# The conformer's norm and gate moved one round sooner, and the output tiles reordered to A, C, scan

## The edit

The taps of the conformer go at 25 a round in place of 22. The mean is taken behind the second chunk of round six (it was behind the first of round seven), the variance behind the third chunk of round six; reciprocal and scaling end round six on VectorE, and silu, gate and the split of y_c into halves fall in round seven. The gate tiles `cz` and `z0` change places. The output tiles come in the order A, C, scan (it was A, four of the scan, C, four of the scan). The two tiles with room of their own are loaded in their turn, not ahead of it. ScalarE copies the sum of A and C out ahead of its last root, not behind it.

```diff
@@ -43,14 +43,14 @@
...
 HALO = {"cm": 4, "cg": KC - 1, "ca": KC - 1, "ac": KA - 1, "ax": KA - 1}
-QUADS = ["ab", "az", "z0", "cz", "z1"]
+QUADS = ["ab", "az", "cz", "z0", "z1"]
 UNITS = 4
...
          [("ac", 0), ("ax", 0), ("ac", 1), ("ax", 1)], [("ac", 2), ("ax", 2), ("ac", 3), ("ax", 3)],
-         [("ab", u) for u in range(UNITS)], [("az", u) for u in range(UNITS)], [("z0", u) for u in range(UNITS)],
-         [("cz", u) for u in range(UNITS)] + [("z1", u) for u in range(UNITS)]]
-
-OUT_K = [0, 1, 2, 3, 4, 5, 6, 7, 12, 13, 14, 15, 8, 9, 10, 11]
+         [("ab", u) for u in range(UNITS)], [("az", u) for u in range(UNITS)], [("cz", u) for u in range(UNITS)],
+         [("z0", u) for u in range(UNITS)] + [("z1", u) for u in range(UNITS)]]
+
+OUT_K = [0, 1, 2, 3, 12, 13, 14, 15, 4, 5, 6, 7, 8, 9, 10, 11]
@@ -68,7 +68,7 @@
...
-SHORT = HALO_TILES + ["ab", "az", "ga_t", "z0", "z0_t", "cz", "z1", "cz_t", "z1_t"]
+SHORT = HALO_TILES + ["ab", "az", "ga_t", "cz", "cz_t", "z0", "z1", "z0_t", "z1_t"]
 SI = {t: i for i, t in enumerate(SHORT)}
@@ -320,13 +320,8 @@
...
                 load_x(c, h)
-
         for t in range(2, len(TILES)):
-            if t not in MORE:
-                load_w(t)
-            for m, j in MORE.items():
-                if t == OUT0 + 1 + j:
-                    load_w(m)
+            load_w(t)
@@ -602,7 +597,7 @@
...
             if n == 7:
-                quad("z0", ACT.Silu)
+                quad("cz", ACT.Silu)
             split_until(x + 2)
@@ -610,21 +605,26 @@
...
             if n == 7:
-
-                eng.wait_ge(cmid_done, 1)
-                act(csq[:], y_c[:], ACT.Square).then_inc(csq_done, 1)
+                eng.wait_ge(cnorm_done, 1)
+                for i in range(N_C):
+                    act(y_c[:, i, :], y_c[:, i, :], ACT.Silu, scale=prm_col("ln_g", i), bias=prm_col("ln_b", i)).then_inc(csilu_done, 1)
             split_until(x + 3)
...
             if n == 6:
+                eng.wait_ge(cmid_done, 1)
+                act(csq[:], y_c[:], ACT.Square).then_inc(csq_done, 1)
                 eng.wait_ge(*short_free_after("ga_t"))
                 act(y_hi[:, 0:N_A, :], y_a[:], ACT.Copy).then_inc(yhi_a, 1)
-            if n == 7:
+            if n == 6:
                 eng.wait_ge(cvar_done, 1)
...
             state_copy(n - 1)
+            if n == 7:
+                eng.wait_ge(*short_free_after("cz_t"))
+                act(y_hi[:, N_A + N_B:N_Y, :], y_c[:], ACT.Copy).then_inc(yhi_c, 1)
             if n == 1:
@@ -636,30 +636,24 @@
...
         silu(2 + n, xs[n % 2])
-        quad("cz", ACT.Silu)
-        split_until(OUT0 + 1)
-        eng.wait_ge(cnorm_done, 1)
-        for i in range(N_C):
-            act(y_c[:, i, :], y_c[:, i, :], ACT.Silu, scale=prm_col("ln_g", i), bias=prm_col("ln_b", i)).then_inc(csilu_done, 1)
+        quad("z0", ACT.Silu)
         split_until(OUT0 + 2)
+        quad("z1", ACT.Silu)
         head_b(0, 4)
-        quad("z1", ACT.Silu)
         split_until(OUT0 + 5)
-        eng.wait_ge(*short_free_after("cz_t"))
-        act(y_hi[:, N_A + N_B:N_Y, :], y_c[:], ACT.Copy).then_inc(yhi_c, 1)
         state_copy(n)
...
         head_b(7, 8)
-        split_until(len(TILES) - 1)
-
-        eng.wait_ge(bms_done, 1)
-        act(r_b[:], ps[:, bS, 0:1], ACT.Sqrt, bias=prm_col("norm_eps")).then_inc(bsd_done, 1)
-
+        split_until(OUT0 + 12)
         eng.wait_ge(o_done, OUT_K.index(N_Y - 1) + 1)
...
             act(ac[:, HALF * h:HALF * (h + 1)], ps[:, h, :], ACT.Copy).then_inc(ac_copied, 1)
+        split_until(len(TILES) - 1)
+
+        eng.wait_ge(bms_done, 1)
+        act(r_b[:], ps[:, bS, 0:1], ACT.Sqrt, bias=prm_col("norm_eps")).then_inc(bsd_done, 1)
@@ -897,7 +891,7 @@
...
                 eng.wait_ge(ea_exp, 4)
-            if n == N_B - 2:
+            if n == N_B - 3:
@@ -907,7 +901,7 @@
...
             eng.wait_ge(cconv_done, N_C)
-            eng.wait_ge(y_read, N_B - 2)
+            eng.wait_ge(y_read, N_B - 3)
             for i in range(N_C):
@@ -941,11 +935,12 @@
...
             if n == N_B - 1:
-                c_mean()
-                eng.wait_ge(*short_free_after("z0"))
-                turn_gate("z0_t", g_tok[0])
+                eng.wait_ge(*short_free_after("cz"))
+                turn_gate("cz_t", g_tok[0])
             long_chunk(x, 1)
             turn(n - 1, 1)
+            if n == N_B - 2:
+                c_mean()
             if n == 6:
@@ -958,7 +953,7 @@
...
             add_state(n - 1, 1)
-            if n == N_B - 1:
+            if n == N_B - 2:
                 c_var()
@@ -969,8 +964,8 @@
...
                     if i == 5:
-                        eng.wait_ge(*short_free_after("cz"))
-                        turn_gate("cz_t", g_tok[1])
+                        eng.wait_ge(*short_free_after("z0"))
+                        turn_gate("z0_t", g_tok[1])
                         turn(n, 0)
@@ -1016,7 +1011,7 @@
...
         own_y(n)
-        eng.wait_ge(*short_free_after("cz_t"))
+        eng.wait_ge(*short_free_after("z0_t"))
         for o in range(4, len(OUT_K) - LAST_OUT):
@@ -1407,9 +1402,6 @@
...
                 mix(2)
-            if last:
-                eng.wait_ge(cmean_done, 1)
-                eng.tensor_tensor(y_c[:], y_c[:], ps[:, bY, 0:P].unsqueeze(1).broadcast_to([P, N_C, P]), ALU.subtract).then_inc(cmid_done, 1)
             if n == 1:
@@ -1418,10 +1410,13 @@
...
                 mix(0)
-            conf_some(5)
+            conf_some(6)
             split_until(x + 2)
...
             expand(n - 1, 1)
+            if n == 6:
+                eng.wait_ge(cmean_done, 1)
+                eng.tensor_tensor(y_c[:], y_c[:], ps[:, bY, 0:P].unsqueeze(1).broadcast_to([P, N_C, P]), ALU.subtract).then_inc(cmid_done, 1)
             if n == 1:
@@ -1433,10 +1428,12 @@
...
             if last:
+                eng.wait_ge(csilu_done, N_C)
                 eng.wait_ge(t_done, 2)
-                gate_b(0, 4, "z0_t").then_inc(s_evac[SI["z0_t"] % 2], 1)
+                eng.tensor_tensor(y_c[:], y_c[:], ps[:, short_bank("cz_t"), :].rearrange("p (i l) -> p i l", l=P),
+                                  ALU.mult).then_inc(s_evac[SI["cz_t"] % 2], 1)
             split_until(x + 4)
-            conf_some(8)
+            conf_some(9)
             evac_long(("x", n), 2)
@@ -1444,7 +1441,7 @@
...
             if n < 4:
-                conf_some(9)
+                conf_some(10)
             for i in range(4):
@@ -1458,40 +1455,38 @@
...
             if n >= 4:
-                conf_some(9)
+                conf_some(10)
             if n == 5:
...
                 eng.tensor_tensor(g_tok[0][:], g_tok[0][:], g_tok[1][:], ALU.mult).then_inc(ga_ready, 1)
+            if n == 6:
+                eng.wait_ge(csd_done, 1)
+                step(eng.reciprocal(rstd[:], rstd[:]))
+                after()
+                eng.tensor_tensor(y_c[:], y_c[:], rstd[:].unsqueeze(1).broadcast_to([P, N_C, P]), ALU.mult).then_inc(cnorm_done, 1)
         n = N_B - 1
         x = TI[("x", n)]
+        eng.wait_ge(yhi_c, 1)
+        eng.tensor_tensor(y_lo[:, N_A + N_B:N_Y, :], y_c[:], y_hi[:, N_A + N_B:N_Y, :].bitcast(F32), ALU.subtract).then_inc(ylo_c, 1)
         split_until(x + 8)
-        eng.wait_ge(csd_done, 1)
-        step(eng.reciprocal(rstd[:], rstd[:]))
-        after()
-        eng.tensor_tensor(y_c[:], y_c[:], rstd[:].unsqueeze(1).broadcast_to([P, N_C, P]), ALU.mult).then_inc(cnorm_done, 1)
         expand(n, 0)
...
         expand(n, 1)
-
-        eng.wait_ge(csilu_done, N_C)
         eng.wait_ge(t_done, 3)
-        eng.tensor_tensor(y_c[:], y_c[:], ps[:, short_bank("cz_t"), :].rearrange("p (i l) -> p i l", l=P),
-                          ALU.mult).then_inc(s_evac[SI["cz_t"] % 2], 1)
+        gate_b(0, 4, "z0_t").then_inc(s_evac[SI["z0_t"] % 2], 1)
         split_until(OUT0 + 3)
...
         gate_b(4, 7, "z1_t").then_inc(yz_done, 1)
-        eng.wait_ge(yhi_c, 1)
-        eng.tensor_tensor(y_lo[:, N_A + N_B:N_Y, :], y_c[:], y_hi[:, N_A + N_B:N_Y, :].bitcast(F32), ALU.subtract).then_inc(ylo_c, 1)
-        for i in range(4):
-            rest_b(i)
         split_until(OUT0 + 6)
...
         gate_b(7, 8, "z1_t").then_inc(yz_done, 1)
-        split_until(OUT0 + 9)
+        for i in range(4):
+            rest_b(i)
+        split_until(OUT0 + 10)
         for i in range(4, N_B):
```

More of the change, by code:

```diff
@@ L654, in _ @@
         head_b(7, 8)
+        split_until(OUT0 + 12)
+        eng.wait_ge(o_done, OUT_K.index(N_Y - 1) + 1)
+        for h in range(2):
+            act(ac[:, HALF * h:HALF * (h + 1)], ps[:, h, :], ACT.Copy).then_inc(ac_copied, 1)
         split_until(len(TILES) - 1)
@@ L658, in _ @@
         act(r_b[:], ps[:, bS, 0:1], ACT.Sqrt, bias=prm_col("norm_eps")).then_inc(bsd_done, 1)
-        eng.wait_ge(o_done, OUT_K.index(N_Y - 1) + 1)
-        for h in range(2):
-            act(ac[:, HALF * h:HALF * (h + 1)], ps[:, h, :], ACT.Copy).then_inc(ac_copied, 1)
         for p, (a, w, _) in enumerate(OUT_PARTS):
```

## What the kernel has to compute

```python
proj = jnp.einsum('bld,dn->bln', rmsnorm(h, pre_g), w_in)      # split into the 12 parts below
# A: y_a = a_b * causal_dwconv(a_c * a_x, 3 taps) * silu(a_z)                      512 channels
# B: y_b = rmsnorm(ssd_scan(silu(causal_dwconv(b_x, b_bm, b_cm; 4 taps)), dt) * silu(b_z))  1024
u = c_a * jax.nn.sigmoid(c_g)                                  # C, the conformer:  512 channels
u = causal_dwconv(u, conf_conv_w, conf_conv_b)                 # 31 taps
u = layernorm(u, conf_ln_g, conf_ln_b)                         # mean and variance over channels
y_c = jax.nn.silu(u) * jax.nn.silu(c_z)
y = jnp.concatenate([y_a, y_b, y_c], axis=-1)                  # (1024 tokens, 2048)
m = jnp.einsum('blm,md->bld', y, w_out)
h = h + rmsnorm(m, post_g)                                     # meta tokens dropped at the end
```

## Baseline

| | |
|---|---|
| measured, median of 3 | 269.72 us |
| profiled execution, its own time | 270.52 us |
| its span, slowest core (all cores 265.9 to 268.8) | 268.8 us |
| TensorE busy | 254.3 us (95%) |
| VectorE busy | 221.4 us (82%) |
| ScalarE busy | 135.1 us (50%) |
| GpSimd busy | 20.5 us (8%) |
| read from memory | 39.07 MB |

### Profiler output for the unedited kernel

How to read it: one execution, slowest core, us unless ns; L and a number is a source line. 1 busy time by engine, 2 the same in 40 slices (tenths; PEclk the granted TensorE clock), 3 DMA queues, 4 the chain that set the end, 5 groups by cost and what they waited for, 6 DMA issues and landing times.

```text
span 268.8 us, 4379 instructions; the slowest of 8 cores (265.9 to 268.8 us)
## 1 busy us (share of the span) xinstructions
PE 254.3 (95%) x1685; PEld 234.6 (87%) x1685; DVE 221.4 (82%) x449; ACT 135.1 (50%) x200; POOL 20.5 (8%) x30
## 2 busy tenths in 40 slices
PE   6399999999999999999999999999999999998891
PEld 6288788999999999999999989988998997886681
DVE  1497976998899957896598799799897778989973
ACT  2597471772698531301304425425344188789843
POOL 3024340000000000000000000000000000022303
PEclk9689999999999999999999999999999999999999
DMA  5999523404510560264075058038029025999902
GB/s 87 329 311 342 223 80 92 145 2 154 168 71 1 160 203 30 79 174 142 0 215 179 0 146 246 0 105 287 0 86 282 24 74 143 316 308 329 288 34 78
DMA packets 11508, 39.87 MB, mean 148 GB/s; under 512 B 1248, under 2 KB 1504, under 8 KB 11488
## 3 DMA queue, kind: packets, MB, share of 16 engines
q1 hardware_dynamic: 11488, 39.60, 48.0%
HBM read 39.07 MB, written 0.52 MB: 147 GB/s over the span
## 4 chain that ended last, share of the span: by engine, by line
PE 73%; DVE 14%; DMA 7%; ACT 3%; issue 1%; SPq 0%; DVEq 0%; ACTq 0%
PE ps L720 13%; PE ps L692 11%; PE ps L691 11%; PE ps L690 11%; PE ps L886 5%; DMA w_raw<-w_tiles 4%; DVE h_lo L1056 4%; DMA x_in<-x_chunk 3%; PE ps L734 3%; PE ps L735 3%; PE ps L736 3%; PE ps L872 3%; DVE x_in L1066 2%; ACT x_in L447 2%; DVE x_in L1063 2%; DVE w_lo L1048 1%
## 5 line engine op out<-in xcount | busy, mean ns | idle before, releaser
L690 PE MATMUL ps<-h_hi,w_hi 128*128 128x346 f32 (+4 forms) x240 | 80.2, 334 | 0.1
L692 PE MATMUL ps<-h_hi,w_lo 128*128 128x346 f32 (+4 forms) x240 | 77.8, 324 | 0.0
L691 PE MATMUL ps<-h_lo,w_hi 128*128 128x346 f32 (+4 forms) x240 | 77.7, 324 | 0.0
L1048 DVE TENSOR_TENSOR w_lo<-w_raw,w_hi 128x1024 fp32r<-128x1024 f32 x42 | 50.7, 1230 | 8.4 <-ACT w_hi L430 8.4
L690 PEld LDWEIGHTS ps<-h_hi,w_hi 128*128 128x128 f32 x240 | 45.8, 191 | 2.0 <-issue 1.6
L692 PEld LDWEIGHTS ps<-h_hi,w_lo 128*128 128x128 f32 x240 | 45.8, 191 | 0.4
L691 PEld LDWEIGHTS ps<-h_lo,w_hi 128*128 128x128 f32 x240 | 45.9, 191 | 0.3
L430 ACT ACTIVATE w_hi<-w_raw 128x1024 fp32r<-128x1024 f32 x42 | 42.3, 1048 | 2.3 <-DMA w_raw<-w_tiles 2.2
L504 ACT ACTIVATE xs<-xr,prm 128x694 f32<-128x694 f32 (+1 forms) x16 | 13.1, 821 | 54.7 <-DVE xr L1088 54.7
L720 PE MATMUL ps<-h_own,w_raw 128*128 128x130 f32 (+2 forms) x288 | 37.3, 285 | 0.0
L720 PEld LDWEIGHTS ps<-h_own,w_raw 128*128 128x128 f32 x288 | 35.8, 190 | 0.0
(11 more groups left out here) (180 smaller groups left out, 349.9 us busy)
## 6 DMA issues: line engine op xcount, KB each, us to landing
w_raw<-w_tiles SPq DMA_DIRECT2D x60, 512.0 KB, 4.9
x_in<-x_chunk SPq DMA_DIRECT2D x2, 940.0 KB, 16.3
x_in<-x_chunk SPq DMA_DIRECT2D x2, 684.0 KB, 10.9
w_raw<-w_tiles SPq DMA_DIRECT2D x4, 256.0 KB, 9.0
more_raw<-w_tiles SPq DMA_DIRECT2D x2, 512.0 KB, 8.6
x_in<-x_chunk SPq DMA_DIRECT2D x2, 456.0 KB, 8.8
pg<-post_g SPq DMA_DIRECT2D x1, 512.0 KB, 7.4
x_tm<-x_own SPq DMA_DIRECT2D x1, 512.0 KB, 8.3
```

The lines of the kernel that those rows point to most:

```text
L690: mm(dst, hi, h_hi[:, k, a:a + w], start=(k == 0), stop=False)
L691: mm(dst, hi, h_lo[:, k, a:a + w], start=False, stop=False)
L692: last = mm(dst, lo, h_hi[:, k, a:a + w], start=False, stop=(k == KD - 1))
L1048: eng.tensor_tensor(halves("lo", s), halves("raw", s), halves("hi", s).bitcast(F32), ALU.subtract).then_inc(wlo_dve, 1)
```

## Measured

The edit saved 0.91% of the run time.

The kernel after takes 267.46 us (median of five runs) against 269.98 us for the kernel before on the same chip: a ratio of 0.9909, 95% interval 0.9889 to 0.9928, so about 2.5 us less (1.9 to 3.0 us). The profiled execution has a slowest core of 265.7 us; the eight cores lie between 264.5 and 265.7 us, where they lay between 265.9 and 268.8 us before. The slowest core of the profile is thus 3.1 us shorter; 0.8 us of that lies in the first tiles, where TensorE waited 5.9 us in all in place of 6.7 us, most of it for the first loads, and is not of the change.

What follows compares the result with a forecast made beforehand. TensorE was taken to lose time only among the output tiles, waiting for VectorE, the engine in arrears. 2.1 us of waits less about 0.6 us of price gave 1.5 us gained: 269.7 to 268.2 us, range 267.3 to 269.7.

Steps and rivals of the forecast that it cites:

- All of TensorE's 2.1 us of waits among the output tiles can go: Output tiles: TensorE's waits, 1.1 us for low halves of weights and 1.0 us for y_lo, can all go.
- The price ahead of the output tiles, 0.6 us: Before the output tiles: earlier taps and a later gate were to take about 0.6 us off the 2.1 us gain.
- the gate's turn of round seven: Round seven: the gate waits behind four silus of ScalarE, which may cost its turn some 0.3 to 0.5 us.
- The lag of VectorE behind TensorE at the first evacuation of round six: Rounds four and five, VectorE nearly full: six of the taps moved earlier were counted as 1.6 us of lag.
- The room before the turn: Second turn of round six: the expansion it needs ends at 189.84, the turn is at 191.54; 1.7 us just holds.
- The conformer's move frees VectorE of 2.3 us and brings in 0.7 us: After round seven: VectorE loses a reciprocal and two multiplies, about 2.3 us, and gains one gate of about 0.7 us.
- The new order lets the scan's `y_lo` be wanted four tiles later: Output tiles: with C ahead of the scan, the 1.88 us of y_lo on VectorE is wanted four tiles later.
- The tiles before the two extra ones land sooner: Output tile loads: the two tiles with their own room load in turn, so those before land sooner; no separate size.
- The last low half was forecast 2.2 us sooner: End of the output tiles: VectorE's last low half of weights ready about 2.2 us sooner, the tail after it unchanged.
- The way to a slower kernel (270.6 us): Rounds six and seven wait for VectorE's 3 us lag, losing over 2.1 us: 270.6 us; slower by over 0.2%: chance 0.13.

## Afterwards

### Why the prediction was right, and which terms were off

The forecast was faster, 268.2 us in a range of 267.3 to 269.7 us; the kernel takes 267.46 us. The direction and the place were right, the gain came out at 2.5 us where 1.5 us was forecast.

**Main cause.** Among the output tiles TensorE waited for what VectorE makes, and the change lets VectorE deliver the last low half of the weights 2.0 us sooner, counted from the first output product (23.7 us after it, where it was 25.7 us). TensorE's waits there fall from 2.1 us to 0.2 us on the slowest core, and the stretch, from the first to the last output product, from 28.7 us to 26.6 us (on a middle core from 28.0 us). That is 2.1 us of the 2.5; the rest is inside the interval of the ratio. On the slowest core VectorE's 2.0 us are made up of three: 0.8 us because ten of its subtractions (eight for the low half of the scan's y, two for weights) are no longer stretched as much by GpSimd's work, 0.7 us because no tile lands late, and 0.6 us because the low half of C's y is made before the output tiles begin. On a middle core, where no tile landed late, the first and the last make up the 1.4 us.

No part of the change is the main one. With the two extra tiles (the output tiles that have room of their own) loaded early again, the full change took 268.69 us (ratio 0.9942 in place of 0.9909), with the old order of output tiles 268.64 us (0.9941), and with the conformer in its old place 268.57 us (0.9933). These losses of 0.24 to 0.33% are about the size of the intervals. Alone each part brings 0.3 to 0.4%.

**All of TensorE's 2.1 us of waits among the output tiles can go.** Right on the slowest core, from which it was read: 1.9 us of it went. But 1.0 us of the 2.1 was the wait for the scan's `y_lo`, and on five of the eight cores that wait was 0.2 us or nothing; the middle cores show 1.1 to 1.5 us of waits, and their stretch fell by 1.4 us.

**The price ahead of the output tiles, 0.6 us.** This term was off, and it had no full working: only 0.3 to 0.5 us of it was named, for the gate's turn of round seven. The lag of VectorE behind TensorE at the first evacuation of round six was put at 1.6 us more, and grew from 1.43 us (188.72 less 187.29) to 3.0 us (189.45 less 186.45), 1.57 us more. The room before the turn was said to just hold: 0.14 us was left of it. Behind the four silus VectorE did sit, 1.97 us ahead of the gate's multiply, where it had sat 1.30 us for a high half. But the delay reached TensorE nowhere: the gate that is turned ahead of the output tiles was ready 1.29 us before its turn and is 0.34 us before it now. From the first turn of round six to the first output product both kernels take 46.8 to 46.9 us. The price was nothing; without it the sum gives 267.6 us.

**The conformer's move frees VectorE of 2.3 us and brings in 0.7 us.** The work is counted rightly as far as it goes, but nearly none of these 1.6 us is what arrives at the end. Just behind the first output product VectorE waits for TensorE's last turn of x: 0.3 us on every core before, and 0.8 us now. The reciprocal (0.95 us) and the first multiply (0.69 us) stood ahead of that wait, so taking them away could bring nothing. Behind it the multiply by C's gate went (0.68 us) and a gate of the scan came in (0.68 us). What pays is a piece that the sum left out: the low half of C's y, 0.68 us, stood among the output tiles (at 243.22 us) and is now made ahead of the wait (at 228.01 us). With the two extra tiles loaded in their turn, the move shortened the stretch from 27.9 to 27.2 us without the new order and from 27.0 to 26.6 us with it; in the first pair 0.3 us of that is again that `y_lo` and `more_lo` are shorter (5.9 to 5.6 us).

**The new order lets the scan's `y_lo` be wanted four tiles later.** Right as a statement, wrong as the reason for the gain. The order is worth 0.6 to 0.9 us of stretch (27.2 to 26.6 us, and 27.9 to 27.0 us without the conformer's move), because VectorE's two-input subtractions meet GpSimd's sums of the squares of y otherwise: eight `y_lo` and two `more_lo` take 5.1 us in place of 5.6 us, or 5.9 us with the conformer where it was. With GpSimd's sums cut to one column they took 4.6 us, and the old order had 26.2 us of stretch on six of eight cores, the new one 26.1 to 26.2 us on all. The Trainium skill, SBUF — State Buffer, section Who interferes with whom, says that a VectorE instruction with two SBUF inputs contends with a GpSimd instruction that reads SBUF. The trace agrees, with 1.13 us for four `y_lo` alone and 1.62 to 1.88 us beside the sums.

**The tiles before the two extra ones land sooner.** Right, and its worth was on the late cores: with this part alone all eight cores have the same stretch, 27.9 us, while the early loads leave 27.9 to 28.7 us. In the kernel before, the slowest core had VectorE idle for 0.70 us at the sixth output tile, with ScalarE 1.19 us for its load; the kernel after has no such wait. The time is that of the slowest core, so this counts in full.

So the direction and the place were worked out, and that the size came near is in part luck. The last low half was forecast 2.2 us sooner and came 2.0 us sooner, but from other terms: the 1.6 us of freed work did not arrive, and 0.8 us from the meeting with GpSimd and 0.6 us from C's low half, on which the forecast did not count, came in its place.

**The way to a slower kernel (270.6 us)** was that VectorE falls 3 us behind in rounds four to six and the turns wait for it. By the trace VectorE was 3.0 us behind at the first evacuation of round six, but 1.43 us of that it had been before; 1.57 us was new, the turn had 1.7 us of room for it, and neither a turn nor a product waited.

### What to carry to other kernels

Where one engine paces the end, count its instructions, but also what each of them meets: a load that is late on some cores, another engine that works beside it, a wait that gives a saving back. Work taken away ahead of a wait that the engine has anyway brings nothing; look for what stands behind the last such wait. Look at all cores, since the time is the slowest one's: here loading the two extra tiles in their turn did nothing for a middle core and 0.8 us for the last. Before work is moved into an earlier, nearly full stretch, read the room ahead of each wait there; 1.6 us of lag cost nothing with 1.7 us of room.

### What was not expected of the hardware

VectorE's subtraction of one 128x1024 tile from another takes 1.2 us by itself and 1.4 to 1.5 us beside GpSimd's sums (2.35 and 2.88 us for two). Which side is held back depends on how they meet. With the old order of output tiles GpSimd's second pair of sums starts first (246.60 us, against 247.01 us), spans 2.21 us, and VectorE is slowed. With the new order VectorE's `more_lo` start first (246.23 us, against 246.32 us) and aren't slowed at all, and GpSimd's pair spans 4.26 us, of which its first sum takes 3.73 us. The Trainium skill, SBUF — State Buffer, section Who interferes with whom, puts it as "Issue order, not op shape, decides who blocks"; the two starts and the two spans agree with that.

The two extra loads, started near 224 us in the kernel before and near 233 us after, held up only some cores, though all ran the same program: on the latest core VectorE waited 0.70 us at the sixth output tile, on five of the eight not at all. What sets the late cores apart is open.
